# First weight unit split in four, output-projection products waiting pair by pair, router logits of the second token tile ahead of most dense products

## What was changed

Three things are changed. The first unit comes in two loads of half the columns of the buffer each (inner tiles k = 0 to 3 and 4 to 7), is split in four parts of two inner tiles, and the first product waits part by part. The output projection's product over pair k waits for that pair alone. After the transposes of tile 1 in the router's stage, TensorE now waits for their low parts at once and does the eight logit products of tile 1 with two dense products of tile 1 between them; the dense products of the second half for tile 0 come after that. Every product is still done.

```diff
@@ -185,9 +185,9 @@
 DT_AFTER = 9
 
 
-def unit_half(t, c):
-
-    return t[:, :].rearrange("p (k f) -> p k f", k=KD)[:, :, c * P:(c + 1) * P]
+def unit_part(t, q):
+
+    return t[:, 512 * q:512 * q + 512]
 
 
 def wait(eng, sem, value):
@@ -423,6 +423,10 @@
                     continue
                 if u >= RING:
                     sp.wait_ge(S["unit_done"], u - RING + 1)
+                if u == 0:
+                    sp.dma_start(raw[0][:, 0:1024], weights[FIRST[name] + n][:, 0:1024]).then_inc(S["half_or_out"], 16)
+                    sp.dma_start(raw[0][:, 1024:], weights[FIRST[name] + n][:, 1024:]).then_inc(raw_ready[0], 16)
+                    continue
                 sp.dma_start(raw[u % RING][:, :], weights[FIRST[name] + n]).then_inc(raw_ready[u % RING], 16)
                 if u == 1:
                     sp.dma_start(const[:, P:], consts[:, P:]).then_inc(S["const_in"], 16)
@@ -432,12 +436,12 @@
                     sp.dma_start(row[:, :], rows.to_broadcast([P, ROWS_W])).then_inc(S["const_in"], 16)
 
             sp.wait_ge(S["fin_ready"], 1)
-            sp.dma_start(out[0:P, :], fin[:, 0, :]).then_inc(S["out_done"], 16)
+            sp.dma_start(out[0:P, :], fin[:, 0, :]).then_inc(S["half_or_out"], 16)
             for c in range(2):
                 s = slice(512 * c, 512 * c + 512)
                 sp.wait_ge(S["fin_ready"], 2 + c)
-                sp.dma_start(out[P:T, s], fin[:, 1, s]).then_inc(S["out_done"], 16)
-            sp.wait_ge(S["out_done"], 16 * 3)
+                sp.dma_start(out[P:T, s], fin[:, 1, s]).then_inc(S["half_or_out"], 16)
+            sp.wait_ge(S["half_or_out"], 16 + 16 * 3)
 
 
         @block.scalar
@@ -487,9 +491,12 @@
                 A(sw[:, 0:n], st[:, 0:n], ACT.Ln, bias=1.0).then_inc(S[ready[2]], 1)
 
             to_T(0)
-            act.wait_ge(raw_ready[0], 16)
-            for c in range(2):
-                A(unit_half(hi[0], c), unit_half(raw[0], c), ACT.Copy).then_inc(S[("first_hi", "w_hi_done")[c]], 1)
+            act.wait_ge(S["half_or_out"], 16)
+            for q in range(4):
+                if q == 2:
+                    act.wait_ge(raw_ready[0], 16)
+                A(unit_part(hi[0], q), unit_part(raw[0], q), ACT.Copy
+                  ).then_inc(S["w_hi_done" if q == 3 else "first_hi"], 1)
             for j in range(1, AHEAD):
                 split(j)
             act.wait_ge(S["const_in"], 64)
@@ -1003,11 +1010,12 @@
             def half_T(u, c, xT, out):
 
                 if u == 0 and c == 0:
-                    pe.wait_ge(S["first_lo"], 1)
                     w = [t[0][:, :].rearrange("p (k f) -> p k f", k=KD) for t in (hi, lo)]
                 else:
                     w = split_unit(u, KD)
                 for k in range(KD):
+                    if u == 0 and c == 0 and k % 2 == 0:
+                        pe.wait_ge(*(S["w_lo_done"], 1) if k == 6 else (S["first_lo"], k // 2 + 1))
                     last = product(out, [t[:, k, c * P:(c + 1) * P] for t in w], [f(k) for f in xT], k == 0,
                                    k == KD - 1)
                 return last
@@ -1017,11 +1025,13 @@
                 half_T(u, 0, xT, outs[0])
                 half_T(u, 1, xT, outs[1]).then_inc(S["unit_done"], 1)
 
-            def tile_N(u, t, xT, k0, ks, outs, start, stop, middle=None):
+            def tile_N(u, t, xT, k0, ks, outs, start, stop, middle=None, ready=None):
 
                 w = split_unit(u, ks)
                 for c in range(4 // ks):
                     for k in range(ks):
+                        if ready:
+                            ready(k0 + k)
                         last = product(outs[c][t], [f(k0 + k)[:, t * P:(t + 1) * P] for f in xT],
                                        [s[:, k, 512 * c:512 * c + 512] for s in w],
                                        start and k == 0, stop and k == ks - 1)
@@ -1364,9 +1374,8 @@
                 last.then_inc(S["att_values"], 1)
 
             def o_tile(n, t, middle=None):
-                pe.wait_ge(S["att_oT_lo"], 4 * (n % 2) + 4)
                 return tile_N(at("o", n), t, tiles(oTh, oTl), 4 * (n % 2), 4, [[PS[:, b, :] for b in O_BANKS[n // 2]]],
-                              n % 2 == 0, n % 2 == 1, middle)
+                              n % 2 == 0, n % 2 == 1, middle, lambda k: pe.wait_ge(S["att_oT_lo"], k + 1))
 
             v_tile(2, 0)
             sb_scores(0)
@@ -1643,10 +1652,6 @@
             to_T_tile(6, 0, hn, 24, 0)
             for n in range(2, 4):
                 wout2_tile(n, 1).then_inc(S["unit_done"], 1)
-            def logits(t):
-                pe.wait_ge(S["tr_lo"], 24 + 2 * t + 2)
-                return small_tile(PS[:, 0, 64 * t:64 * t + 36], t, 40, 36)
-
             def dense(half, t, middle=None):
                 return tile_N(gate_up_at(0, half), t, hT, 4 * half, 4, [[PS[:, b, :] for b in DENSE]], half == 0,
                               half == 1, middle)
@@ -1673,9 +1678,21 @@
 
             logits_and_dense()
             to_T_tile(6, 1, hn, 24, 0)
+            pe.wait_ge(S["tr_lo"], 24 + 4)
+            w = split_unit(gate_up_at(0, 0), 4)
+            x = [[f(k)[:, P:T] for f in hT] for k in range(KD)]
+
+            def dense_part(k):
+                return product(PS[:, DENSE[1], :], x[k], [s[:, k, :] for s in w], k == 0, False)
+
+            for k in range(KD):
+                last = product(PS[:, 0, 64:100], x[k], [s[:, k, 40:76] for s in (wsh, wsl)], k == 0, k == KD - 1)
+                if k in (2, 5):
+                    dense_part(k // 3)
+            last.then_inc(S["small_mm"], 1)
+            dense_part(2)
+            dense_part(3).then_inc(S["unit_done"], 1)
             dense(1, 0)
-            logits(1).then_inc(S["small_mm"], 1)
-            dense(0, 1).then_inc(S["unit_done"], 1)
             dense(1, 1, ranks).then_inc(S["unit_done"], 1)
 
             def chunk(g, n, bank):
@@ -1875,10 +1892,10 @@
                 step(stt(out, sx[:, 0:n], 0.0, sv[:, 0:n], ALU.max, ALU.add))
 
             to_T(0)
-            for c in range(2):
-                dve.wait_ge(S[("first_hi", "w_hi_done")[c]], 1)
-                tt(unit_half(lo[0], c), unit_half(raw[0], c), unit_half(hi[0], c).bitcast(F32), ALU.subtract
-                   ).then_inc(S[("first_lo", "w_lo_done")[c]], 1)
+            for q in range(4):
+                dve.wait_ge(*(S["w_hi_done"], 1) if q == 3 else (S["first_hi"], q + 1))
+                tt(unit_part(lo[0], q), unit_part(raw[0], q), unit_part(hi[0], q).bitcast(F32), ALU.subtract
+                   ).then_inc(S["w_lo_done" if q == 3 else "first_lo"], 1)
             for j in range(1, AHEAD):
                 split(j)
             dve.wait_ge(S["small_act"], 2)
```

## What the kernel has to compute

```python
zxbcdt = u @ w_in                          # first product of the program
...
o = o.transpose(0, 2, 1, 3).reshape(b, l, SB_WIDTH)
return o @ w_o                             # output projection, 16 heads of 64
...
pg = jax.nn.softmax(t @ w_rg + b_rg)       # router: 4 groups
p_top, g_top = lax.top_k(pg, 1)
le = (t @ w_re + b_re).reshape(T, N_GROUPS, EXPERTS_PER_GROUP)   # and 32 experts
v2, e2 = lax.top_k(le_g, TOPK_IN_GROUP)
...
a = jax.nn.silu(einsum('td,edf->tef', t, w_e_gate[gi])) * einsum('td,edf->tef', t, w_e_up[gi])
y = y + einsum('tef,te,efd->td', a, comb[:, gi], w_e_down[gi])
```

## The kernel as it stood

| | before |
|---|---|
| time, median of 3 | 1255.67 us (1254.38 to 1255.75) |
| profiled execution: its time, its span | 1256.04 us, 1254.3 us |
| TensorE busy | 1228.6 us, 98% |
| VectorE busy | 813.9 us, 65% |
| ScalarE busy | 585.3 us, 47% |
| share of TensorE in the chain that ended last | 88% |
| waits of TensorE at the three places: first product, output projection, ranks | 1.3, 1.0, 1.0 us |
| steps of the chain at full clock: a matmul of 512 columns, one of 36 columns | 0.23 us, 0.11 us |

### One profiled run, no edit

One profiled execution on the slowest core, in us unless ns is written; L12 is line 12 of the kernel. 1 busy time (PEld: TensorE's weight loads), 2 busy tenths in 40 slices (PEclk: granted clock), 3 DMA queues, 4 the chain that ended last, 5 costly groups with the idle time before them and its releaser, 6 DMA issues.

```text
span 1254.3 us, 18218 instructions
## 1 busy us (share of the span) xinstructions
PE 1228.6 (98%) x7594; PEld 991.6 (79%) x7594; DVE 813.9 (65%) x1061; ACT 585.3 (47%) x766; POOL 108.2 (9%) x100
## 2 busy tenths in 40 slices
PE   8999999999999999999999999999999999999996
PEld 8999987899999799889999968988988854444432
DVE  6989777678877864677885585686646653333323
ACT  6665896354443555645444446483742322122212
POOL 0000752100000000000000000001610000000000
PEclk9999999999999999999999999999999999999999
DMA  8543324587877642256776536442134779999992
GB/s 349 190 168 134 135 102 185 185 329 275 304 277 292 229 175 104 99 200 242 274 276 219 197 139 221 151 150 101 35 134 168 289 290 404 421 421 421 421 421 113
DMA packets 41622, 289.72 MB, mean 231 GB/s; under 512 B 4637, under 2 KB 5045, under 8 KB 7488
## 3 DMA queue, kind: packets, MB, share of 16 engines
q1 hardware_dynamic: 35712, 252.76, 52.8%
q0 software_dynamic: 5824, 35.74, 7.6%
HBM read 286.38 MB, written 2.11 MB: 230 GB/s over the span
## 4 chain that ended last, share of the span: by engine, by line
PE 88%; DVE 7%; ACT 2%; issue 1%; DMA 1%; POOL 0%; DVEq 0%; SPq 0%; ACTq 0%
PE banks L992 20%; PE banks L993 19%; PE banks L994 19%; PE banks L1719 8%; PE banks L1758 5%; PE banks L1685 2%; PE banks L1768 2%; PE banks L1571 2%; DVE w_lo L1849 2%; DVE conv L1895 1%; PE banks L1051 1%; PE banks L1175 1%; PE banks L1352 1%; PE banks L1183 1%; PE banks L1239 1%
## 5 line engine op out<-in xcount | busy, mean ns | idle before, releaser
L1849 DVE TENSOR_TENSOR w_lo<-raw,w_hi 128x2048 fp32r<-128x2048 f32 x143 | 328.6, 2303 | 78.5 <-ACT w_hi L453 78.4
L992 PE MATMUL banks<-hT_hi,w_hi 128*128 128x256 f32 x1120 | 318.2, 284 | 1.3 <-DVE w_lo L1880 1.3
L994 PE MATMUL banks<-hT_hi,w_lo 128*128 128x256 f32 x1120 | 316.8, 283 | 0.0
L993 PE MATMUL banks<-hT_lo,w_hi 128*128 128x256 f32 x1120 | 316.8, 283 | 0.0
L453 ACT ACTIVATE w_hi<-raw 128x2048 fp32r<-128x2048 f32 x143 | 272.3, 1909 | 16.3 <-DMA raw<-weights 16.3
L992 PEld LDWEIGHTS banks<-hT_hi,w_hi 128*128 128x128 f32 x1120 | 214.5, 192 | 4.6 <-issue 3.4
L993 PEld LDWEIGHTS banks<-hT_lo,w_hi 128*128 128x128 f32 x1120 | 214.7, 192 | 1.1
L994 PEld LDWEIGHTS banks<-hT_hi,w_lo 128*128 128x128 f32 x1120 | 214.6, 192 | 0.0
L1719 PE MATMUL banks<-raw_m,group_T 128*64 128x512 f32 (+1 forms) x512 | 109.2, 579 | 0.0
L992 PE MATMUL banks<-w_hi,act_hi 128*128 128x512 f32 x256 | 100.2, 391 | 0.4 <-DVE act_lo L2058 0.4
L993 PE MATMUL banks<-w_lo,act_hi 128*128 128x512 f32 x256 | 100.0, 390 | 0.0
(11 more groups left out here) (428 smaller groups left out, 1905.0 us busy)
## 6 DMA issues: line engine op xcount, KB each, us to landing
raw<-weights SPq DMA_DIRECT2D x144, 1024.0 KB, 4.8
raw_m<-weights SPq DMA_DIRECT2D x94, 1024.0 KB, 10.4
mod_raw<-weights POOLq DMA_DIRECT2D x24, 1024.0 KB, 5.1
ln_gain_bias<-ln_rows POOLq DMA_DIRECT2D x4, 1024.0 KB, 6.3
h<-x SPq DMA_DIRECT2D x2, 512.0 KB, 4.4
h<-x POOLq DMA_DIRECT2D x1, 1024.0 KB, 5.6
rms_gain<-rms_rows POOLq DMA_DIRECT2D x2, 512.0 KB, 5.9
h_rows<-h POOLq DMA_DIRECT2D x1, 1024.0 KB, 4.4
```

Source lines behind the costliest of these rows:

```text
L992: mm(out, a[0], b[0], start=start, stop=False)
L993: mm(out, a[0], b[1], start=False, stop=False)
L994: return mm(out, a[1], b[0], start=False, stop=stop)
L1849: tt(lo[u % RING][:, :], raw[u % RING][:, :], hi[u % RING][:, :].bitcast(F32), ALU.subtract).then_inc(S["w_lo_done"], 1)
```

## On the chip

New time over old: 1.0033, so close to no change.

| | before | changed |
|---|---|---|
| time, median of 7 | 1255.3 us (1254.38 to 1255.75) | 1259.22 us (1258.9 to 1260.18) |
| ratio | | 1.0033, 95% interval 1.0023 to 1.0043 |
| profiled execution: its time, its span | 1256.04, 1254.3 us | 1258.9, 1257.1 us |
| TensorE busy | 1228.6 us | 1233.5 us |

The kernel is 3.9 us slower.

A forecast was written before the change was run, and what follows sets the result against it. TensorE, busy 98% of the span, was taken as the bound almost everywhere; 1.3 + 1.0 - 0.5 = 1.8 us off gave 1253.8 us, range 1252.3 to 1255.6.

The forecast's parts named there:

- no change that counts: Whole kernel: a time change below 0.2% (2.5 us); chance of same 0.60, faster 0.33, slower 0.07.
- First product: Kernel start: quarter parts let the first matmul start near 9.9 instead of 11.36; 1.3 us off.
- Output projection: Output projection: the 0.95 us wait for the last pair is filled with products over pairs 4 to 6; 1.0 us off.
- Router: Router stage: order gains at best 0.6 us, low clock costs about 1 us more; 0.5 us lost expected.
- 0.6 us won by the order: Router: ten dense products ahead of the ranks, which start near 1003.9 at full clock against 1004.50; at best 0.6 us off.
- about 1 us lost to the clock: Router: a hole of 1.4 us holds the 0.50 clock longer, into the logits, costing about 1 us more.
- slow case: Router: low clock through all logits and two dense products, 4.1 us becoming 8.2; ranks 3.2 us later, time near 1256.6 us.

## Looking back

### Why the prediction was wrong

The forecast was 1253.8 us (1252.3 to 1255.6), most likely no change that counts; the kernel took 1259.22 us against 1255.3, 3.9 us more. The main cause is TensorE's clock in the router: it stood at 0.50 of 2.4 GHz for some 13.6 us (990.1 to 1003.7) instead of 3.4 us (991.7 to 995.1). TensorE was busy for 12.2 us of it (1.0 in the transposes, 11.2 from 992.48 on). At the low level its matmuls start 0.43 us apart instead of 0.23 (512 columns) and 0.21 instead of 0.11 (36 columns), so that the low clock cost about 5.7 us, against 1.6 us before. That difference, 4.1 us, is nearly all of the 4.6 us by which the router's stage grew; the order itself accounts for about 0.5 us. It was shown from both sides: with the router's old order put back alone the kernel took 1253.5 us, and with the changed order but all logits computed eight times side by side and TensorE's wait filled with unread matmuls, so that the clock stayed at 1.00, it took 1254.08 us.

- First product, forecast 1.3 us off. Right mechanism, wrong size. The first matmul came 1.11 us earlier (10.25 against 11.36), but only 0.7 us was left at the attention: the second unit was split 0.57 us later, behind one more load in the queue, and became the next limit. The forecast had named that limit and not priced it.
- Output projection, forecast 1.0 us off. Right: the wait of 0.95 us went, and TensorE's lead grew from 0.69 to 1.71 us.
- Together the two gave a lead of 1.70 us at the router's transposes against the 2.3 forecast. With the old router put back, they are worth 2.2 us in the time (0.8 to 3.1 us by the interval of the ratio, 0.9975 to 0.9994).
- Router, forecast 0.5 us lost, as 0.6 us won by the order and about 1 us lost to the clock. This is the step that failed; the stage lost 4.6 us. The larger error is the clock: "a hole of 1.4 us should hold the low clock longer, into the logits, at a cost of about 1 us". The hole is TensorE's wait, behind the transposes of tile 1, for their low parts. The sign was right, but the low clock cost 4.1 us more than before. The forecast took the rise after some 4 us of busy TensorE as a matter of being busy. In the kernel before it came so, with transposes and then dense matmuls of 512 columns; the change put matmuls of 36 columns in their place. With these the clock stayed down with TensorE 100% busy, for 7.7 us until the dense products came behind them and for 3.5 us more in those. With the wait kept and only these matmuls made 288 columns wide, the clock was back at 996.6, 4.0 us behind the wait, and the time was 1256.61 us. So the width of tile 1's logits alone accounts for 2.6 of the 5.1 us between the changed kernel and the one whose clock stayed at 1.00. The other 2.5 us went when the logits of tile 0 were made wide too and the wait was filled; the share of the wait in it was not tested, so the forecast may have been right that the hole costs about 1 us. With the wait half filled (0.72 of 1.41 us left) and the logits narrow the time was 1257.24 us, and in the profiled execution the clock fell in the middle of the logits.
- The smaller error in the same step is the order, "at best 0.6 us off". The forecast set the new order at full clock against ranks at 1004.50, a time that holds 3.4 us of low clock. With both at full clock, ranks start 11.89 us behind the transposes in the old order and 12.87 us in the new one with wide logits: no gain, but a loss of 1.0 us, of which the wider logits are about 0.5. Ranks wait for ten dense products and all logits, and moving logits ahead only trades the 1.0 us of waiting at the ranks for 1.4 us of waiting at the transposes.
- The forecast's slow case (low clock through all logits and two dense products, 1256.6 us) had the right picture and still stopped too early: the low clock also covered the first eight dense matmuls behind them, 1000.18 to 1003.7, before it rose. Its own terms also add up to ranks 3.5 us later (4.1 us more from a start 0.6 us earlier), not 3.2.

The Trainium skill's page "TensorE: Matmul & The Clock Gate" lays the fall of the clock, in its section "HAM oscillation — how this bites in real kernels", to long waits of the engine, and advises an order of work without them. In this case the trace agrees in part only. In the changed kernel the clock fell at 990.1, in transposes that follow a wait of 1.10 us. But with all dense products of tile 1 put ahead of its logits it fell at 1000.8, with no gap since 992.43. The same page, in "Wait — 56ns, not 53.3ns?", gives 427 ns from one matmul of 512 columns to the next at the low level and 216 ns at the high one. The traces here agree at the low level, with 0.43 us, and are some 5% longer at the high one, with 0.23 us.

What stays open, beside the share of the wait: why the clock fell in the transposes of tile 1 in some profiles (the kernel before, the changed one, dense products first, wide logits of tile 1 alone) and not in others (old order put back, wait half filled). Up to the transposes these profiles hold the same instructions in the router, and the same wait of 1.10 us.

### What to carry to other kernels

When TensorE's work is reordered near a wait, look at the granted clock there, not only at busy time: narrow matmuls in a row (36 columns here) did not bring the clock back after a wait and did not surely keep it up. Wide matmuls first and narrow ones later brought it back here, but it fell again behind the narrow ones, and that kernel still took 1257.52 us; the old order, at 1253.5 us, was the best. Before moving a small product ahead of large ones to shorten a chain, add up what the engine must do anyway before the chain's next step, with both orders at the same clock; here that sum left nothing to win. A narrow matmul could be made wide at little cost (0.13 us with 288 columns against 0.11 with 36), and in the two kernels where this was done it went with a clock that came back sooner or stayed up.

### What the runs showed of the hardware

- A TensorE that is busy all the time can run at 0.50: in the changed kernel with matmuls of 36 columns 0.21 us apart and a dense product after every third product, for 7.7 us (992.48 to 1000.18). With 288 columns in the same places it was back at 1.00 after 4.0 us.
- The clock can fall while the engine is busy: with the wait half filled it went from 1.00 to 0.50 at about 995.3, between logits; with all dense products of tile 1 ahead of its logits at about 1000.8, some 0.7 us behind the last of the 24 logit matmuls, in matmuls of 512 columns.
- The same kernel does not always pay the same. Of 25 executions of the kernel before, the eight with a mean granted clock of 0.995 took 1256.3 to 1256.71 us, the six with 0.999 took 1254.22 to 1255.06 us. With all logits wide and the wait filled the ten lay within 0.5 us (1253.79 to 1254.31, all 0.998). The clock is not all of it: of 19 further executions of the kernel before, twelve stood at 0.997 and took 1254.33 to 1256.12 us.
